# An eighth weight place, made of two small buffers, for the experts of a decoder step

### Which function is being tuned?

```python
def moe_swiglu(x, wr, br, w1, w3, w2):
    logits = (x @ wr).astype(jnp.float32) + br.astype(jnp.float32)
    top_val, top_idx = lax.top_k(logits, TOP_K)          # 2 of 8 experts for each row
    gates = jax.nn.softmax(top_val, axis=-1)
    combine = jnp.einsum('btk,btke->bte', gates, jax.nn.one_hot(top_idx, N_EXPERTS, dtype=jnp.float32))
    y = jnp.zeros_like(x)
    for e in range(N_EXPERTS):
        h = jax.nn.silu(x @ w1[e]) * (x @ w3[e])
        y = y + (combine[..., e:e + 1].astype(x.dtype) * h) @ w2[e]
    return y
...
xp = deepnorm(xp, ap, ln1_g[layer], ln1_b[layer])        # LN(ALPHA * x + attention)
xp = deepnorm(xp, moe_swiglu(xp, *mw), ln2_g[layer], ln2_b[layer])
```

### Which lines change?

The two buffers sqT (its first 2048 columns) and cache (2048) become an eighth place: each takes one half of a slab, by rows of the weights, and a load into it is issued as two transfers for every one. The slabs are dealt round eight places in the order `RING` up to pass 6, so that slab s of pass i waits for slab s-2 of pass i-1 (slabs 0 and 1 for slabs 4 and 5 of pass i-2); from pass 7 on each waits for the same slab of the pass before. The first slabs are loaded in another order. The norm rows, which lay in sqT and cache, go to parts of yT, hT, rw and ktv, and three of the four wait for other events than before.

```diff
@@ -232,12 +232,16 @@
         listed = scr[0:1, 1216:1232]
         match = scr[0:1, 1232:1616].rearrange("p (i q) -> p i q", i=16)
         beyond = scr[:, 1040:1064].rearrange("p (t e) -> p t e", t=3)
-        seventh = scr[:, 2048:6144]
+        spread = scr[:, 2048:6144]
+        halves_of = (flat(sqT)[:, 0:2048], cache[:, :])
+        RING = (0, 1, 6, 2, 3, 7, 4, 5)
+        SPREAD, SPLIT = 6, 7
         bnp = mean[:, 0:144].rearrange("p (t c) -> p t c", t=3)
         mv = var[:, 0:6].rearrange("p (t a) -> p t a", t=3)
         tstd, tscale, nmean, nbias = rstd[:, 0:3], rstd[:, 4:7], rstd[:, 8:11], rstd[:, 12:15]
         lsb = silu[:, 0, :]
-        gbc = [flat(sqT)[:, D * a:D * a + D] for a in range(2)]
+        gbc = [flat(yT)[:, 0:D], flat(hT)[:, 4096:4096 + D]]
+        gbl = [flat(rw)[:, D:2 * D], ktv[:].rearrange("p t c -> p (t c)")]
         res = scr[:, :].rearrange("p (t k d) -> p t k d", t=3, k=2)
         silug = silu[:].rearrange("p a t -> p (a t)")[:, 0:512].rearrange("p (a n) -> p a n", a=2)
 
@@ -264,7 +268,7 @@
         consts_in, even_in, idx_in = sem("consts_in"), sem("even_in"), sem("idx_in")
         x_in = [sem(f"x_in{i}") for i in range(4)]
         first_in = sem("first_in")
-        slab_in = [sem(f"slab_in{s}") for s in range(NSLOT + 1)]
+        slab_in = [sem(f"slab_in{s}") for s in range(NSLOT + 2)]
         pool_consts, causal_w = sem("pool_consts"), sem("causal_w")
         group_done = sem("group_done")
         group_free = sem("group_free")
@@ -348,13 +352,25 @@
             return CAP * i if isinstance(i, int) and i < 4 else CAP * i + WIDE - CAP
 
         def home(s, i):
-            return (s - (min(i, 3) if isinstance(i, int) else 3)) % (NSLOT + 1)
-
-        def moe_slab(s, i):
-            where = slot[home(s, i)][:, :] if home(s, i) < NSLOT else seventh
-            if s < 4:
-                return where.rearrange("p (k w n) -> p k w n", k=2, w=2)
-            return where.rearrange("p (k n) -> p k n", k=4)
+            return RING[(6 * (min(i, 6) if isinstance(i, int) else 6) + s) % 8]
+
+        def transfers(s, i):
+            return 16 * (2 if s < 4 else 1) * (2 if home(s, i) == SPLIT else 1)
+
+        def whole(h):
+            return slot[h][:, :] if h < NSLOT else spread
+
+        def w13_row(i, k):
+            h = home(k // 2, i)
+            if h == SPLIT:
+                return halves_of[k % 2].rearrange("p (w n) -> p w n", w=2)
+            return whole(h).rearrange("p (k w n) -> p k w n", k=2, w=2)[:, k % 2]
+
+        def w2_row(i, m):
+            h = home(4 + m // 4, i)
+            if h == SPLIT:
+                return halves_of[m % 4 // 2].rearrange("p (k n) -> p k n", k=2)[:, m % 2]
+            return whole(h).rearrange("p (k n) -> p k n", k=4)[:, m % 4]
 
         def up_views(s):
             v = slot[s][:, :].rearrange("p (w k n) -> p w k n", w=2, k=KD)
@@ -485,13 +501,23 @@
                         load(s, v[:, 4 * j:4 * j + 4, :], src.rearrange("(i d) n -> d i n", d=64))
 
             def load_expert(s, e, i):
+                h = home(s, i)
                 if s < 4:
                     for w, src in enumerate((moe_w1[0], moe_w3[0])):
-                        rows = src[bass.ds(e, 1), 256 * s:256 * s + 256, :]
-                        load(home(s, i), moe_slab(s, i)[:, :, w, :], rows.rearrange("e (k p) n -> p (e k) n", p=P))
+                        rows = src[bass.ds(e, 1), 256 * s:256 * s + 256, :].rearrange("e (k p) n -> p (e k) n", p=P)
+                        if h == SPLIT:
+                            for k in range(2):
+                                load(h, halves_of[k][:, D * w:D * w + D], rows[:, k])
+                        else:
+                            load(h, whole(h).rearrange("p (k w n) -> p k w n", k=2, w=2)[:, :, w, :], rows)
                 else:
-                    rows = moe_w2[0][bass.ds(e, 1), CH * (s - 4):CH * (s - 4) + CH, :]
-                    load(home(s, i), moe_slab(s, i), rows.rearrange("e (k p) n -> p (e k) n", p=P))
+                    rows = moe_w2[0][bass.ds(e, 1), CH * (s - 4):CH * (s - 4) + CH, :].rearrange(
+                        "e (k p) n -> p (e k) n", p=P)
+                    if h == SPLIT:
+                        for k in range(2):
+                            load(h, halves_of[k].rearrange("p (k n) -> p k n", k=2), rows[:, 2 * k:2 * k + 2])
+                    else:
+                        load(h, whole(h).rearrange("p (k n) -> p k n", k=4), rows)
...
@@ -524,35 +550,37 @@
             sp.dma_start(v_s[0, :, 0].rearrange("b h d -> b (h d)"), kvs[:, 256:512]).then_inc(kv_stored, 16)
             sp.dma_start(ki_s[0, :, 0], kit[0:8, 2, :]).then_inc(kv_stored, 16)
             sp.wait_ge(so_done, 1)
-            for s in range(4):
+            for s in range(2):
                 load_expert(s, 0, 0)
             sp.wait_ge(o_copied, 8)
-            load_expert(0, 1, 1)
-            for s in (4, 5):
-                slot_free(s, None)
+            for s in range(2, NSLOT):
                 load_expert(s, 0, 0)
+            for s in range(2):
+                slot_free(S_OOUT[s], None)
+                load_expert(s, 1, 1)
+
             def next_expert(i):
 
                 e = sp.value_load(qlist[0:1, i:i + 1] if isinstance(i, int) else qlist[0:1, bass.ds(i, 1)],
                                   min_val=0, max_val=2 * NE - 1) % NE
                 for s in range(NSLOT):
-                    if not isinstance(i, int) or i > 3:
+                    if not isinstance(i, int):
                         used(s, i - 1)
-                    elif s:
-                        used(s - 1, i - 1)
-                    elif i > 1:
-                        used(5, i - 2)
+                    elif s < 2:
+                        used(s + 4, i - 2)
+                    else:
+                        used(s - 2, i - 1)
                     load_expert(s, e, i)
 
-            for s in range(1, NSLOT):
-                used(s - 1, 0)
+            for s in range(2, NSLOT):
+                used(s - 2, 0)
                 load_expert(s, 1, 1)
             sp.wait_ge(passes_ready, 1)
             many = sp.value_load(npass[0:1, 0:1], min_val=1, max_val=MAXP - 7)
             sp.wait_ge(list_ready, 1)
-            for i in range(2, 6):
+            for i in range(2, 7):
                 next_expert(i)
-            with sp.Fori(6, many + 7) as i:
+            with sp.Fori(7, many + 7) as i:
                 next_expert(i)
             for t in range(2):
                 sp.wait_ge(final_ready, t + 1)
@@ -683,10 +711,13 @@
                         pool.wait_ge(k_mm, 4 * (u // 2) + 4)
                         gather_v(b)
             pool.wait_ge(so_done, 1)
-            for a, v in enumerate((ln2_g, ln2_b)):
-                pool.dma_start(cache[:, D * a:D * a + D], v[1:2, :].to_broadcast([P, D])).then_inc(gb_in, 16)
-            for a, v in enumerate((ln1_g, ln1_b)):
-                pool.dma_start(gbc[a], v[1:2, :].to_broadcast([P, D])).then_inc(gb_in, 16)
+            pool.dma_start(gbc[1], ln1_b[1:2, :].to_broadcast([P, D])).then_inc(gb_in, 16)
+            pool.wait_ge(kv_stored, 96)
+            pool.wait_ge(o_copied, 8)
+            pool.dma_start(gbl[1], ln2_b[1:2, :].to_broadcast([P, D])).then_inc(gb_in, 16)
+            pool.wait_ge(l_done, 1)
+            pool.dma_start(gbc[0], ln1_g[1:2, :].to_broadcast([P, D])).then_inc(gb_in, 16)
+            pool.dma_start(gbl[0], ln2_g[1:2, :].to_broadcast([P, D])).then_inc(gb_in, 16)
 
 
             pool.wait_ge(rows_cleared, 16)
@@ -1293,12 +1324,12 @@
                     if first and k == KD // 2:
                         pe.wait_ge(xq_copied, 2)
                     if k % 2 == 0:
-                        arrived(home(k // 2, i), 32)
+                        arrived(home(k // 2, i), transfers(k // 2, i))
                     for t in range(nt):
                         for j in range(4):
                             mm = pe.matmul(ps[t][32 * j:32 * j + 32, :].rearrange("p (w n) -> p w n", w=2),
                                            xgT[:, cap * k + 32 * t:cap * k + 32 * t + 32],
-                                           moe_slab(k // 2, i)[:, k % 2, :, 256 * j:256 * j + 256],
+                                           w13_row(i, k)[:, :, 256 * j:256 * j + 256],
                                            start=(k == 0), stop=(k == KD - 1))
                         if k == KD - 1:
                             mm.then_inc(w13_done, 1)
@@ -1326,7 +1357,7 @@
                     for j in range(4):
                         mm = pe.matmul(ps[4 + t][32 * j:32 * j + 32, 0:256],
                                        hTs[:, t, m % 2, 32 * (m // 2):32 * (m // 2) + 32],
-                                       moe_slab(4 + m // 4, i)[:, m % 4, 256 * j:256 * j + 256], start=(m == 0), stop=(m == KD - 1))
+                                       w2_row(i, m)[:, 256 * j:256 * j + 256], start=(m == 0), stop=(m == KD - 1))
                     return mm
 
```

(12 more changed lines are left out.)

### What does the profiler show before the change?

One profiled execution on the slowest core, in us unless ns is written; L12 is line 12 of the kernel. 1 busy time (PEld: TensorE's weight loads), 2 busy tenths in 40 slices (PEclk: granted clock), 3 DMA queues, 4 the chain that ended last, 5 costly groups with the idle time before them and its releaser, 6 DMA issues.

```text
span 807.7 us, 14630 instructions
## 1 busy us (share of the span) xinstructions
PE 757.3 (94%) x6239; PEld 526.6 (65%) x6239; DVE 342.9 (42%) x826; ACT 126.4 (16%) x333; POOL 167.7 (21%) x265
## 2 busy tenths in 40 slices
PE   6999999999999999999998689999999999979865
PEld 4888878999999999867675347743443344433321
DVE  0164336866777654162597831365023010120107
ACT  0020023111100001131212452151010010000011
POOL 3400377252400000022123631023101101110120
PEclk9999999999999999999998799999999999999998
DMA  8899897999944245999424928949999999999991
GB/s 256 292 355 351 276 290 206 307 297 346 323 144 143 73 144 168 295 292 248 145 105 143 329 80 337 408 173 319 394 410 409 396 395 363 394 395 410 397 398 63
DMA packets 112659, 227.55 MB, mean 282 GB/s; under 512 B 25090, under 2 KB 64330, under 8 KB 109396
## 3 DMA queue, kind: packets, MB, share of 16 engines
q1 hardware_dynamic: 96580, 177.13, 62.1%
q0 software_dynamic: 12080, 42.48, 16.2%
q10 hardware_dynamic: 3936, 7.01, 2.7%
HBM read 203.04 MB, written 23.57 MB: 281 GB/s over the span
## 4 chain that ended last, share of the span: by engine, by line
PE 78%; SPq 7%; DVE 6%; DMA 5%; ACT 2%; issue 1%; POOL 1%; ACTq 0%; DVEq 0%
PE ps L913 24%; PE ps L767 21%; PE ps L1299 13%; SPq L409 6%; PE ps L1327 6%; DMA slot<-moe_w 2%; PE ps L818 2%; DMA slot<-w_in_even 1%; DMA scr<-r_rows,rowk 1%; PE ps L1237 1%; PE ps L994 1%; PE ps L1169 1%; PE ps L1146 1%; PE ps L1117 1%; PE ps L1131 1%
## 5 line engine op out<-in xcount | busy, mean ns | idle before, releaser
L767 PE MATMUL ps<-xw,slot 128*128 128x264 f32 x512 | 125.7, 402 | 6.6 <-DMA slot<-w_in_even 6.6
L1299 PE MATMUL ps<-slot,hT 128*32 128x512 f32 x1056 | 116.4, 593 | 8.3 <-DMA slot<-moe_w 6.8
L767 PEld LDWEIGHTS ps<-xw,slot 128*128 128x128 f32 x512 | 99.0, 196 | 28.0 <-DMA slot<-w_in_even 9.3
L1299 PEld LDWEIGHTS ps<-slot,hT 128*32 128x32 f32 x1056 | 33.8, 110 | 85.8 <-issue 71.5
L913 PE MATMUL ps<-sqT,slot 128*128 128x132 f32 x640 | 78.3, 276 | 0.0
L913 PEld LDWEIGHTS ps<-sqT,slot 128*128 128x128 f32 x640 | 75.0, 190 | 0.0
L1327 PE MATMUL ps<-slot,hT 128*32 128x256 f32 x1216 | 68.3, 380 | 0.9 <-DMA slot<-moe_w 0.9
L913 PE MATMUL ps<-rw,slot 128*128 128x132 f32 x480 | 60.7, 275 | 0.0
L767 PE MATMUL ps<-yT,slot 128*128 128x264 f32 x256 | 59.5, 388 | 0.0
L913 PEld LDWEIGHTS ps<-rw,slot 128*128 128x128 f32 x480 | 57.1, 189 | 0.3 <-ACT rw L1466 0.2
L2332 DVE TENSOR_TENSOR yT<-silu,ps 128x256 f32<-128x256 f32 x19 | 8.0, 422 | 113.7 <-ACT silu L1663 113.7
(11 more groups left out here) (473 smaller groups left out, 957.7 us busy)
## 6 DMA issues: line engine op xcount, KB each, us to landing
slot<-moe_w SPq DMA_DIRECT2D x50, 1024.0 KB, 15.8
slot<-moe_w SPq DMA_DIRECT2D x16, 2048.0 KB, 14.4
slot<-ffn_w SPq DMA_DIRECT2D x22, 1024.0 KB, 13.5
scr<-moe_w SPq DMA_DIRECT2D x14, 1024.0 KB, 17.7
slot<-ffn_w SPq DMA_DIRECT2D x8, 1408.0 KB, 6.2
slot<-w_in_even SPq DMA_DIRECT2D x4, 2048.0 KB, 17.9
r_rows<-silu ACTq DMA_DIRECT2D x1, 6528.0 KB, 33.4
slot<-k_pages SPq DMA_DIRECT2D x6, 1024.0 KB, 6.2
```

Source lines behind the costliest of these rows:

```text
L767: mm = pe.matmul(out, lhs(k), rhs(k), start=(k == 0), stop=(k == n - 1))
L1299: mm = pe.matmul(ps[t][32 * j:32 * j + 32, :].rearrange("p (w n) -> p w n", w=2), xgT[:, cap * k + 32 * t:cap * k + 32 * t + 32], moe_slab ...
```

### What were the times without the change?

| | before |
|---|---|
| median of 3 runs | 806.77 us (804.89 to 807.61) |
| profiled execution: its time / its span | 809.63 us / 807.7 us |
| TensorE matmul busy | 757.3 us, 94% of the span |
| queue of the weights (q1) | 177.13 MB, 62.1% of 16 engines' span |
| read from and written to DRAM | 203.04 MB, 23.57 MB |
| TensorE waiting for expert weights, 540 to 808 us, L1299 / L1327 / L1366 | 9.2 / 0.9 / 2.7 us |
| the same, 540 to 697 us | none |
| start of the gathers of the tail, L739 | 777.38 us |

### What did the forecast say?

The expert stage was taken as bound by its start, then by weight transfers. The extra slab's 5.1 us and the closed hole's 3.1 us summed to 8.2 us saved, giving 798.6 us, range 795.8 to 803.6 us.

### Did it help?

Change in run time: -0.9%.

| | before | after |
|---|---|---|
| median | 806.01 us (804.89 to 807.61, 4 runs) | 799.23 us (798.27 to 801.57, 4 runs) |
| ratio, 95% interval | | 0.991 (0.9883 to 0.9938) |
| profiled execution: time / span | 809.63 / 807.7 us | 801.57 / 799.8 us |
| first gate-and-up matmul of pass 0 | 540.13 us | 539.60 us |
| gathers of the tail start | 777.38 us | 770.51 us |

The kernel is 6.8 us faster, 0.9%. The work is the same to the byte; what changed is when the weights are moved.

What follows compares the result with a forecast made beforehand.

Steps and rivals of the forecast that it cites:

- The pause, forecast at 3.1 us: Transfers behind the four-tile pass, 660 to 680 us: slabs starting two releases ahead lift 346 to 410 GB/s, saving 3.1 us.
- The extra slab, forecast at 5.1 us: Idle stretch before 540 us: an eighth place lets one more 2.1 MB slab be fetched, leaving 5.1 us less to move.
- The norm rows are off the path: Norm rows in their new buffers: only moved, they land before they are read; no time was put on them.
- The last pass still waits for the same slab of the pass before, and this doesn't show: Last pass's weight loads: the old wait remains, but the queue is full then, so it shouldn't show.
- TensorE is fast enough, and the transfers stay the limit: Last gate-and-up slab: TensorE could reach it at 762.5 us, before its new landing at about 765.4 us.
- The tail moves along unchanged: Tail behind the last gate-and-up slab: it shifts with the landing and keeps its length.
- The way to a slower kernel: Extra slab and later norm rows hit the row scatter at 539 to 548 us, halves cost rate: 809.5 us; slower 0.05.

### Why the prediction held, and which term was mis-sized

The forecast was 798.6 us for a kernel that took 799.23, down from 806.01.

**Main cause.** The expert stage is bound by its weight transfers, and the change takes two pauses out of them together: one more slab of 2.1 MB is moved in the idle stretch before the first pass (6 GB/s became 169 GB/s in 530 to 540 us), and the pause behind the four-tile pass is gone (346 became 396 GB/s in 660 to 680 us). The last gate-and-up slab, on which the tail hangs, lands 227.2 us after the first expert matmul instead of 233.5.

**Neither half alone changes the time measurably.** The prediction added 5.1 us for the slab and 3.1 us for the pause, and didn't say that the first hangs on the second. With the eighth place but the old waits from pass 4 on, the kernel took 806.16 us against 806.09: the transfers arrived one slab early at a release that TensorE gives at a fixed time, and the pause grew by 2.0 MB, the very slab. With the longer dealing but seven places it took 805.47 us (ratio 0.9987, 0.9963 to 1.001). In this stream a head start reaches the end only if nothing between resets it. The sum came near since the change makes both moves.

**The pause, forecast at 3.1 us, is the term that was mis-sized: it gave 0.7 us.** With seven places and the pause closed, the last gate-and-up slab landed 232.8 us after the first expert matmul instead of 233.5. There are two reasons. First, not all of the missing rate was a pause: the forecast measured 346 against 410 GB/s, but 660 to 665 us still runs at 348 GB/s after the change, with the transfer engines fully busy (share 1.03), so that the pause was (396 - 346) x 20 us = 1.0 MB, or 2.4 us at 410 GB/s. Second, of the bytes won, 0.6 MB or 1.5 us belonged to slabs behind the one that the tail waits for: some 1.33 MB of them were in by the landing instead of 0.73, with seven places as with eight, moved by transfer engines running ahead of the slowest. The time between the first and the last engine of that slab's load was 4.1 us, where after a pause it was 2.3 us. That leaves 2.4 - 1.5 = 0.9 us, against 0.7 measured. Each landing is read from one execution; with the norm rows alone moved it came after 234.0 us, so half a microsecond either way means little. That later slabs get in the way of earlier ones was tested and fell: without the last pass's w2 slabs the landing came after 226.9 us instead of 227.2. What makes one engine fall behind wasn't tried and stays open.

**The extra slab, forecast at 5.1 us, gave about that, once the pause was closed.** Between the kernel with seven places and the changed one, both dealt round through pass 6, the landing came 5.6 us sooner (232.8 and 227.2 us after the first expert matmul). From the first release to that landing the weight queue moved 83.13 MB in the one and 81.02 MB in the other, one slab less, or 5.1 us at 410 GB/s. The two terms together are 6.3 us at the landing, where 8.2 were forecast.

**The norm rows are off the path:** right. Moved alone they left 806.3 us against 806.09.

**The last pass still waits for the same slab of the pass before, and this doesn't show:** right. While its loads were issued, 720 to 760 us ran at 396 to 410 GB/s.

**TensorE is fast enough, and the transfers stay the limit:** right. It waits 4.6 us for weights, all in the last pass, where it waited 12.8 us from pass 5 on.

**The tail moves along unchanged:** nearly. It took 29.3 us instead of 30.3, as the gathers landed in 7.9 us instead of 9.0; with 1.33 instead of 0.73 MB of the last weights already in, fewer were left to share with. With the last w2 slabs left out altogether the median gather landed after 4.3 us, against 5.2 us in the changed kernel and 6.2 us before. With seven places and the pause closed the tail took 29.3 us too. So part of what the landing lost came back here, a term that the prediction had put at nothing. The sum of the profiled pair is 0.5 us of an earlier start, 6.3 and 1.0 us, 7.9 us of span with rounding; the medians differ by 6.8 us.

**Part of the nearness is luck.** The forecast of 8.2 us was 1.4 us more than the 6.8 measured. It lies only 0.6 us from the measured time because it started from 806.77 us, where the median of four runs is 806.01, and the tail's 1.0 us covered part of what the landing missed.

**The way to a slower kernel** was priced through the extra slab and the norm rows running into the row scatter, and through transfers in halves costing rate. Neither happened: 540 to 560 us moved 307 GB/s against 296, and 720 to 740 us, with halved slabs among the loads, ran at 410 GB/s.

### What carries over to other kernels?

In a stream of loads limited by transfers, ask whether any pause between the added place and the end will swallow the head start; find the pauses first, by the rate in equal stretches, and ask of each whether its end is set by the transfers or by the consumer's release. A lower rate with the transfer engines fully busy is no pause, and closing a pause won't bring it back. Two changes that each measured as nothing were worth 0.9% together, so such a pair has to be tried as a pair. When counting bytes saved before a deadline, count what has been moved by then in both kernels: some of what looks saved is engines running ahead of the slowest.

### What did the runs show of the hardware that was not expected?

- A load is split over transfer engines that drift apart when their queue never empties: the median time between the first and the last step of a load's semaphore went from 1.6 us in 545 to 620 us to 3.4 us in 740 to 775 us, and up to 5.7 us. In the kernel before, it fell from 3.0 to 1.5 us behind the pause at 665 to 680 us.
- Within the weight queue later loads cost earlier ones nothing: 4.2 MB queued behind the last gate-and-up slab changed its landing by 0.3 us, of 227 us from the first expert matmul.
- One core moved 408 to 413 GB/s, nearly all of it weights from DRAM, in its fastest stretches of 20 us; in most others the rate dips for some 5 us to about 350 GB/s with the transfer engines fully busy (348 GB/s at share 1.03 in 660 to 665 us), which wasn't looked into. The Trainium skill, "DMA: Bandwidth & Descriptors", section "Specifications", gives 435 GB/s as the ceiling of the fabric; no run here came above 413 GB/s over 20 us.
